# Splitting weight chunks five ahead of the side work instead of three, in a hybrid decoder layer on 8 cores

**Trace summary.** How to read it: one execution, slowest core, us unless ns; L and a number is a source line. 1 busy time by engine, 2 the same in 40 slices (tenths; PEclk the granted TensorE clock), 3 DMA queues, 4 the chain that set the end, 5 groups by cost and what they waited for, 6 DMA issues and landing times.

```text
span 673.6 us, 7225 instructions; the slowest of 8 cores (666.4 to 673.6 us)
## 1 busy us (share of the span) xinstructions
PE 556.8 (83%) x2497; PEld 418.4 (62%) x2497; DVE 532.5 (79%) x605; ACT 407.2 (60%) x527; POOL 171.8 (26%) x152
## 2 busy tenths in 40 slices
PE   5997988997997977688977788778778876987887
PEld 5885766876886756567745665545446543754565
DVE  3787868788667799978788888888788786887785
ACT  3855467242338643374577767777677676767674
POOL 8852763463226345562500000000000000000000
PEclk9999998998999898898989788999898899799987
DMA  8986876543455877566999899999999999999993
GB/s 225 273 236 180 283 231 197 177 134 118 139 150 181 257 213 235 170 187 213 295 337 322 282 312 334 344 334 328 338 332 330 333 339 324 298 334 341 325 329 124
DMA packets 50949, 175.71 MB, mean 261 GB/s; under 512 B 5852, under 2 KB 8240, under 8 KB 50912
## 3 DMA queue, kind: packets, MB, share of 16 engines
q1 hardware_dynamic: 49648, 172.38, 79.2%
q10 hardware_dynamic: 800, 2.65, 1.5%
q0 software_dynamic: 464, 0.21, 0.3%
HBM read 174.94 MB, written 0.28 MB: 260 GB/s over the span
## 4 chain that ended last, share of the span: by engine, by line
DMA 33%; PE 26%; DVE 25%; ACT 9%; issue 6%; SPq 1%; ACTq 0%; DVEq 0%
DMA raw<-in_weights 31%; DVE w_lo L848 11%; PE main L1210 5%; PE main L1212 5%; PE main L1211 5%; DVE h_lo L848 5%; ACT w_hi L547 5%; ACT h_hi L547 2%; DMA raw<-in_w_kv 2%; PE side L1493 1%; DVE buf L1084 1%; PE main L1216 1%; PE side L1484 1%; PE main L1217 1%; DVE gdn_k L1033 1%
## 5 line engine op out<-in xcount | busy, mean ns | idle before, releaser
L848 DVE TENSOR_TENSOR w_lo<-raw,w_hi 128x1024 fp32r<-128x1024 f32 x198 | 273.1, 1390 | 73.7 <-ACT w_hi L547 72.2
L547 ACT ACTIVATE w_hi<-raw 128x1024 fp32r<-128x1024 f32 x198 | 206.6, 1056 | 68.4 <-DMA raw<-in_weights 54.7
L848 DVE TENSOR_TENSOR h_lo<-raw,h_hi 128x1024 fp32r<-128x1024 f32 x97 | 124.3, 1291 | 24.9 <-ACT h_hi L547 23.8
L547 ACT ACTIVATE h_hi<-raw 128x1024 fp32r<-128x1024 f32 x97 | 102.1, 1056 | 34.0 <-DMA raw<-in_weights 32.7
L1210 PE MATMUL main<-w_hi,h_hi 128*128 128x512 f32 (+1 forms) x220 | 88.8, 404 | 9.9 <-DVE w_lo L848 8.6
L1216 PE MATMUL side<-w_hi,h_own 128*128 128x512 f32 x152 | 68.2, 448 | 22.5 <-DVE w_lo L848 17.7
L1212 PE MATMUL main<-w_hi,h_lo 128*128 128x512 f32 (+1 forms) x220 | 84.3, 383 | 0.0
L1211 PE MATMUL main<-w_lo,h_hi 128*128 128x512 f32 (+1 forms) x220 | 84.1, 382 | 0.0
L1217 PE MATMUL side<-w_lo,h_own 128*128 128x512 f32 x152 | 62.6, 412 | 0.0
L1216 PEld LDWEIGHTS side<-w_hi,h_own 128*128 128x128 f32 x152 | 30.4, 200 | 49.2 <-DVE w_lo L848 39.3
L489 POOL TENSOR_TENSOR w_lo<-raw,w_hi 128x1024 fp32r<-128x1024 f32 x22 | 58.8, 2672 | 1.8
(11 more groups left out here) (298 smaller groups left out, 838.9 us busy)
## 6 DMA issues: line engine op xcount, KB each, us to landing
raw<-in_weights SPq DMA_DIRECT2D x320, 512.0 KB, 6.7
raw<-in_w_kv SPq DMA_DIRECT2D x8, 272.0 KB, 10.4
buf<-gate_rows ACTq DMA_DIRECT2D x4, 512.0 KB, 7.6
x_sb<-in_x SPq DMA_DIRECT2D x3, 512.0 KB, 8.1
x_sb<-in_x SPq DMA_DIRECT2D x2, 256.0 KB, 3.3
x_sb<-in_x_own_t ACTq DMA_DIRECT2D x1, 512.0 KB, 7.8
out<-buf SPq DMA_DIRECT2D x2, 128.0 KB, 1.7
band<-in_mask POOLq DMA_DIRECT2D x1, 128.0 KB, 7.6
```

What stands on the lines that cost most here:

```text
L547: act.activation(parts(c)[0], raw_tiles(c), ACT.Copy).then_inc(hi_ready, 1)
L848: dve.tensor_tensor(w_l, raw_tiles(c), w_h.bitcast(F32), ALU.subtract).then_inc(lo_ready, 1)
```

**Old kernel.**

| what | value |
|---|---|
| time, median of 3 runs | 675.86 us (675.43 to 677.31) |
| the profiled execution's own time | 675.36 us |
| its span, slowest core | 673.6 us |
| spans of the 8 cores | 666.4 to 673.6 us |
| PE busy | 556.8 us (83%) |
| DVE busy | 532.5 us (79%) |
| ACT busy | 407.2 us (60%) |
| DMA | 175.71 MB, mean 261 GB/s |
| chain that ended last | DMA 33%, PE 26%, DVE 25%, ACT 9%, issue 6% |

**Task.**

```python
def hybrid_layer(x, ...):
    h = rms_norm(x, norm1_g)
    proj = jnp.einsum('bsd,de->bse', h, w_in)
    (cb, cc, cx, aq, ak, av, gq, gk, gv, gz, gb, ga) = jnp.split(proj, split_points, axis=-1)
    yc = ...   # short gated convolution, group RMSNorm
    ya = ...   # sliding-window attention, 8 heads
    yg = ...   # gated DeltaNet, 8 heads, chunked, with a triangular inverse
    mix = jnp.concatenate([yc, ya, yg], axis=-1)
    x = x + jnp.einsum('bse,ed->bsd', mix, w_out)
    h2 = rms_norm(x, norm2_g)
    hid = jnp.square(jax.nn.relu(jnp.einsum('bsd,df->bsf', h2, w_up)))
    return x + jnp.einsum('bsf,fd->bsd', hid, w_down)
```

**Patch.** From iteration 8 on, ScalarE and VectorE split chunk c + 5 where they split chunk c + 3. Iteration 8 splits chunks 11, 12 and 13 to get there. The place of the split within the iteration, the buffers, the loads, GpSimd and TensorE are as before.

```diff
-    AHEAD = 3
+    AHEAD, FURTHER = 3, 5
...
+        def split_at(c):
+
+            return range(c + (AHEAD if c == CPB else FURTHER), c + FURTHER + 1)
...
             for c in range(CHUNKS):
-                if c < CPB or c >= EARLY:
+                if c < CPB:
                     hi_of(c + AHEAD)
+                elif c >= EARLY:
+                    for o in split_at(c):
+                        hi_of(o)
...
                 side_work(c)
                 if CPB <= c < EARLY:
-                    hi_of(c + AHEAD)
+                    for o in split_at(c):
+                        hi_of(o)
...
             for c in range(CHUNKS):
-                if c < CPB or c >= EARLY:
+                if c < CPB:
                     lo_of(c + AHEAD)
+                elif c >= EARLY:
+                    for o in split_at(c):
+                        lo_of(o)
...
                 side_work(c)
                 if CPB <= c < EARLY:
-                    lo_of(c + AHEAD)
+                    for o in split_at(c):
+                        lo_of(o)
```

**After the run.** The kernel now needs 1.1% more time.

The changed kernel is slower: 685.93 us median of 6 runs (680.77 to 702.59) against 677.06 us for the kernel before (6 runs as well), a ratio of 1.0107 with a 95% interval of 1.0058 to 1.0155, some 7 us. Some executions of any of these kernels are slower by some per cent, with one half of the cores at a lower granted clock (here those of 697.35 and 702.59 us); they are in the medians but not in the ratios. In the profiled execution (685.01 us) the cores span 673.8 to 683.2 us, before 666.4 to 673.6 us.

What follows compares the result with a forecast made beforehand. TensorE, with VectorE close behind, sets the pace to about 330 us, then the saturated weight stream. 675.9 - 5 (waits) - 3 (stream) + 3 (tail), and a little caution, gave 671.5 us, 8 times in 10 between 665.5 and 677.

Steps and rivals of the forecast that it cites:

- I estimate 5 us gained of the 22: Before 330 us, two more chunks of reserve shorten TensorE's 22.2 us of low-half waits; 5 us gained, some returning as side-result waits.
- Another 3 us: Splits free raw buffers two chunks sooner, so the weight stream saturates up to two chunks ahead, at about 1.6 us each.
- The tail gives 3 us back: At the end, ScalarE's last hidden-block copy and relu come behind later splits, delaying TensorE's fold and last matmuls about 3 us.
- The same lag in the 15 hidden blocks before costs nothing: In the earlier hidden blocks, later copies cost nothing, since TensorE has a fifth of its time free and can catch up.
- The way to slower that the forecast named: In the first 330 us side steps queue behind two unneeded splits; nothing gained, tail stays: 678 us; slower by over 0.3%: 0.17.

**Why the prediction was wrong.**

The forecast was 671.5 us, faster by 4 us; the kernel took 685.93 us against 677.06 us, a ratio of 1.0107, some 7 us slower. The sum had three terms: 5 us gained from shorter waits for low halves, 3 us gained from a weight stream that comes earlier, 3 us lost in the tail. The first failed, and failed the most, the second did not come, the third held. Times at which chunks are finished or have landed are means of the 8 cores where no core is named.

- **"I estimate 5 us gained of the 22" waited for low halves: wrong, and the main cause of the outcome.** The waits did go: on core 3, from 30 to 352 us, they fell from 24.6 us to 0. But TensorE's waits for side results (convolutions, the triangular inverse, the DeltaNet output) rose from 16.0 to 48.2 us, 7.6 us more in all. The forecast allowed that some of the time would come back; more than all of it did. ScalarE and VectorE work in program order, so each side step of iteration c now stands behind the splits up to c + 5, of which TensorE has no need yet, and TensorE waits for that step with its chunks ready. TensorE was 4.9 us late at chunk 67 and 6.9 us at chunk 111. The weight stream, which sets the pace from there on, was late by 4.4 us at the end of w_out and 3.6 us at the last chunk. Five ahead in the first 112 iterations alone gave a ratio of 1.0137, and with the two cores of its trace that had a low clock left out, data that were 4.4 us late at the last chunk.
- **Up to chunk 95 the price is VectorE's own time.** With VectorE's splits of chunks 14 to 111 cut to half their columns, five ahead was 0.7 us ahead of three ahead at chunk 95; with full ones it was 3.8 us behind. Where five ahead began at iteration 66, two more splits of 2.9 us each stood before a convolution step, it ended 5.5 us later, and TensorE waited 7.7 us for the PSUM bank that this step frees.
- **The wait for a free half buffer is not the cause**, though it grew from 8.2 to 37.6 us on ScalarE: three ahead with such waits put in (28.2 us, iterations 8 to 65) ran at a ratio of 0.999 (0.9965 to 1.0015). Nor is TensorE's lower granted clock: with five ahead in the first 112 iterations alone six cores kept the clock of the kernel before (0.93 to 0.96) and were 4.4 us late at the last chunk.
- **"Another 3 us" from a stream that enters its saturated stage two chunks ahead: wrong, no run shows it.** With five ahead from iteration 112 alone the data were 0.8 us late at the end of w_out and 2.1 us at the last chunk, not 3 us early. With five ahead throughout they were no earlier than with five ahead stopped at iteration 111 (4.4 and 4.1 us late at the end of w_out).
- **"The tail gives 3 us back": right, and of that size.** On core 3 the copy of the last hidden block moved from 658.64 to 661.57 us, and the relu from 661.34 to 664.32, behind the last split. TensorE finished the last chunk 8.1 us after its data had landed, for 5.1 us before: 3.0 us more. This is also why five ahead from iteration 112 alone was 2.6 us slower (ratio 1.0038): 8.3 us for 5.1 us.
- **"The same lag in the 15 hidden blocks before costs nothing": right.** TensorE's wait for the copies rose from 18.0 to 48.7 us on core 3, and the data, 4.4 us late at the start of the MLP, were 3.6 us late at its end. The same holds for the last DeltaNet output. A side step behind the split of chunk c + 5 can't begin before that chunk has landed, and that output was written 2.7 to 2.8 us after the landing of chunk 128 with three ahead and of chunk 130 with five. It came 7.2 us late, TensorE waited 4.5 us for it (0.5 us before), and the stream ran on.
- **The way to slower that the forecast named, side steps queued behind splits without need, is what happened**, priced there at 678 us with nothing gained in the first part. It was given too little weight, and its price was too low: the first part lost time. VectorE busy 43.9 of 50 us and GpSimd busy beside it were in the profile of before.

By the forecast's terms the last data were to come 5 + 3 = 8 us earlier and came 3.6 us later, and the tail was to take 3 us and took 3.0 us: 3.6 + 3.0 = 6.6 us in the traces, against a measured ratio that is worth 7.2 us.

What stays open is why five ahead loses 3 us from chunk 95 to 111, and 5.1 us with the lighter VectorE: ScalarE waits there for no data and for no buffer. One thing that moves with the change was not tested. GpSimd splits every fourth chunk from 23 to 119 by itself (25 chunks, not 22 as said ahead), so ScalarE and VectorE have an iteration without a split whenever c + 3 is such a chunk, now whenever c + 5 is; other side steps than before have a split in front of them. This may also be why four ahead (ratio 1.0157) costs no less than five, with 4.4 of its 5.5 us at chunk 131 lost behind chunk 67. Which side step each further split delays was not traced one by one.

**What to carry to other kernels.**

In this kernel a deeper reserve on in-order engines was bought with the lateness of everything that stands behind the extra work; before deepening one, look whether the engine that makes the reserve has idle time in that stretch, and what else the consumer takes from it. A wait that disappears from the list says nothing until the other waits of the same engine have been added up again. Where a stream is just in time, a step placed behind the work on chunk c + n also waits for chunk c + n to land; here that was free as long as more of the stream was to come, and cost 3.0 us at the end.

**What the runs showed of the hardware.**

- A low-half split on VectorE takes longer beside GpSimd. In the kernel before, on core 3, 254 splits that overlap no split of GpSimd have a median of 1.23 us, and 32 that lie for more than half of their length beside one have 2.06 us, the longest 3.47 us (from the start times and lengths in the trace). So two splits put before a convolution step while GpSimd was busy cost 2.9 us each, where the mean of the profile page says 1.39. The Trainium skill, SBUF — State Buffer, section "SBUF: two separate sides", states that VectorE and GpSimd share one pair of SBUF ports under an exclusive lock, which an instruction of VectorE with two SBUF inputs takes too against one of GpSimd that reads SBUF. The trace agrees in that such splits are stretched, by 0.83 us in the median and 2.24 us at most, less than one low half on GpSimd takes (mean 2.67 us).
- The granted clock was lower with five ahead in the MLP, for about the same amount of work. Between 400 and 500 us on core 3 TensorE was busy 78.74 us at a granted clock of 0.97 with three ahead and 76.48 us at 0.85 with five; with five ahead from iteration 112 alone it was 0.86, and with three ahead again from 112 on 0.97. A share of 1 is 2.4 GHz, 0.5 the lower level of 1.2 GHz, so the mean of 0.85 is a larger part of the stretch at the lower level. What differs there is that TensorE stands idle for up to 5.6 us at a time (14 waits for the copies of the hidden blocks, up to 1.9 us before) and then works through chunks that lie ready; that this is what lowers the clock is argued from these four traces; no run tried it by itself. It cost little, as the stream sets the pace in this stage (4.4 us late at its start, 3.6 us at its end).
- In the stage with a DMA share of 1.00 a chunk of 0.512 MB came every 1.6 us, and a side step placed behind the split of a given chunk ended 2.7 to 2.8 us after that chunk had landed, in the mean of the cores, in all nine kernels traced.
